# A layer-norm statistic as a row, an output slot by tiles, and matmuls in the waits, in a four-layer hybrid decoder

**Profiler page.** The page is one execution under the profiler, slowest core; times in us unless marked ns, Lnnn a source line. Parts: engine busy times, 40 slices in busy tenths (PEclk is TensorE's granted clock), DMA queues, the critical chain, the costliest instruction groups (busy, mean ns, idle before and its releaser), DMA issues.

```text
span 1561.1 us, 33329 instructions
## 1 busy us (share of the span) xinstructions
PE 1438.9 (92%) x12506; PEld 1310.9 (84%) x12506; DVE 969.4 (62%) x2096; ACT 727.4 (47%) x1414; POOL 609.9 (39%) x728
## 2 busy tenths in 40 slices
PE   8997989999999988878999999999998899799985
PEld 7996978888888866668989988988897699799885
DVE  5577562555564565536657877977977643646755
ACT  4676242444455344413445454544644422467721
POOL 4564532222212110156134544443544645256531
PEclk9998979999999998988789999999999799899987
DMA  5222343667667667522122323333432132223221
GB/s 158 77 73 56 89 122 116 191 198 233 205 211 224 213 204 213 155 68 67 34 70 71 109 75 110 109 86 85 112 109 86 57 107 86 79 72 87 72 59 58
DMA packets 282537, 179.72 MB, mean 115 GB/s; under 512 B 18906, under 2 KB 280826, under 8 KB 282376
## 3 DMA queue, kind: packets, MB, share of 16 engines
q1 hardware_dynamic: 282376, 177.58, 39.0%
HBM read 160.67 MB, written 16.86 MB: 114 GB/s over the span
## 4 chain that ended last, share of the span: by engine, by line
PE 57%; DVE 22%; ACT 7%; issue 7%; SPq 3%; POOL 3%; DMA 1%; DVEq 0%; ACTq 0%; POOLq 0%
PE proj L1839 8%; PE proj_lo L1839 7%; PE proj L198 6%; PE proj_lo L1070 5%; PE proj_lo L198 5%; PE proj L1070 4%; DVE conv L2341 3%; PE r L1081 3%; PE x L1165 2%; PE s L1126 2%; POOL w_low L173 1%; DVE m L2370 1%; DVE m L2386 1%; DVE h L686 1%; PE s L1093 1%
## 5 line engine op out<-in xcount | busy, mean ns | idle before, releaser
L173 POOL TENSOR_TENSOR w_low<-w_raw,w_high 128x256 fp32r<-128x256 f32 x608 | 528.0, 899 | 852.5 <-ACT w_high L164 852.5
L164 ACT ACTIVATE w_high<-w_raw 128x1024 fp32r<-128x1024 f32 x152 | 160.4, 1055 | 142.9 <-PE proj_lo L1839 51.1
L1839 PE MATMUL proj<-xh,w_high 128*128 128x288 f32 x440 | 137.9, 313 | 3.4 <-POOL w_low L173 2.2
L1839 PE MATMUL proj<-xh,w_low 128*128 128x288 f32 x440 | 132.6, 301 | 0.0
L1839 PE MATMUL proj<-xl,w_high 128*128 128x288 f32 x440 | 132.4, 301 | 0.0
L1839 PE MATMUL proj_lo<-xh,w_high 128*128 128x256 f32 x440 | 129.4, 294 | 0.0
L1839 PE MATMUL proj_lo<-xl,w_high 128*128 128x256 f32 x440 | 126.3, 287 | 0.0
L1839 PE MATMUL proj_lo<-xh,w_low 128*128 128x256 f32 x440 | 125.5, 285 | 0.0
L1839 PEld LDWEIGHTS proj_lo<-xh,w_high 128*128 128x128 f32 x440 | 85.5, 194 | 10.2 <-issue 10.2
L1839 PEld LDWEIGHTS proj<-xh,w_high 128*128 128x128 f32 x440 | 86.2, 196 | 7.3 <-POOL w_low L173 3.7
L1839 PEld LDWEIGHTS proj<-xh,w_low 128*128 128x128 f32 x440 | 86.0, 195 | 0.0
(11 more groups left out here) (487 smaller groups left out, 4350.6 us busy)
## 6 DMA issues: line engine op xcount, KB each, us to landing
k_pages<-in_cache_k SPq DMA_DIRECT2D x256, 128.0 KB, 2.7
v_pages<-in_cache_v SPq DMA_DIRECT2D x256, 128.0 KB, 2.4
w_raw<-in_c_in_w SPq DMA_DIRECT2D x48, 512.0 KB, 4.0
w_raw<-in_a_in_w SPq DMA_DIRECT2D x32, 512.0 KB, 3.9
w_raw<-in_b_in_w SPq DMA_DIRECT2D x32, 512.0 KB, 4.4
w_raw<-in_a_out_w SPq DMA_DIRECT2D x16, 512.0 KB, 4.1
st<-in_state_ssd_h SPq DMA_DIRECT2D x16, 512.0 KB, 5.1
out_ssd_h_sample<-st SPq DMA_DIRECT2D x16, 512.0 KB, 5.7
```

Source lines behind the costliest of these rows:

```text
L164: act.activation(k.wh[par][:], k.raw[par][:], ACT.Copy).then_inc(k.sem["w_hi"], 1)
L173: step = pool.tensor_tensor(k.wl[par][:, tiles, :], k.raw[par][:, tiles, :], k.wh[par][:, tiles, :], ALU.subtract)
L1839: mm = pe.matmul(out, w[par][:, i, :], x[:, i, cols], start=first and opens and i == 0 and n == 0, stop=last and i == KT - 1 and n == 2, s ...
```

**Old kernel.**

| what | value |
|---|---|
| time, median of 3 | 1559.03 us (1549.67 to 1560.87) |
| profiled execution | 1562.84 us, span 1561.1 us |
| mean granted TensorE clock | 0.940 |
| TensorE busy | 1438.9 us, 92% |
| VectorE, ScalarE, GpSimd busy | 969.4, 727.4, 609.9 us |
| chain that ended last | TensorE 57%, VectorE 22%, ScalarE 7%, issue 7% |

**Reference program.**

```python
def rglru_mixer(x, conv_buf, h0, in_w, conv_w, conv_b, r_w, r_b, i_w, i_b, lam, out_w):
    gate, u = jnp.split(x @ in_w, 2, axis=-1)
    u, new_buf = causal_dwconv(u, conv_buf, conv_w, conv_b)
    ...
    _, h = lax.associative_scan(combine, (a, bterm), axis=1)
    y = (h.astype(x.dtype) * jax.nn.silu(gate)) @ out_w
...
def layer_norm(x, g, b):
    mu = jnp.mean(xf, -1, keepdims=True)
    var = jnp.mean(jnp.square(xf - mu), -1, keepdims=True)
    return (xf - mu) * lax.rsqrt(var + EPS) * g + b
...
for i in range(DEPTH):
    ...                     # fp, fs: the mixer of layer i
    xp = layer_norm(DN_ALPHA * xp + fp, ln_g[i], ln_b[i])
    xs = layer_norm(DN_ALPHA * xs + fs, ln_g[i], ln_b[i])
```

**Patch.** Inner norms: two ones-matmuls per column part give the mean and mean square as rows (`r`, and `x` or `proj_lo`); ScalarE squares the mean, VectorE subtracts, and ScalarE takes exp(-0.5 ln(var + eps)) into `s`. The bias is added to `xT` by a separate pass, behind the tiles' `xh` (none in layer 0), and `xl` adds it itself. The next layer's second slot's high columns are multiplied two tiles behind the first slot. A layers: the second output slot's low columns go to bank `s` by tiles, and tile 6 is rounded ahead of the last square root. `keep_busy` puts matmuls whose results are not used into waits. In layer B's last stretch, GpSimd alternates the sums that rebuild x with the low parts of the weights.

```diff
+def multiply_new_x(pe, k, s, use, layer):
...
+    for i in range(KT):
+        pe.wait_ge(k.sem["x_tile"], KT * (layer - 1) + i + 1)
+        products(0, k.proj[:, 0, 0:T - HALF], i, slice(HALF, T))
+        mm = products(0, k.proj_lo[:, 0:HALF], i, slice(0, HALF))
+        if i == KT - 1:
+            mm.then_inc(k.sem["pe_slot"], 1)
+        if i >= NEXT_BEHIND:
+            next_high(i - NEXT_BEHIND)
+    for i in range(KT - NEXT_BEHIND, KT):
+        next_high(i)
...
+def keep_busy(pe, k, par, count, out=None):
+
+    for _ in range(count):
+        pe.matmul(k.proj[:, 1, :] if out is None else out, k.wh[par][:, 0, :], k.wh[par][:, 0:4, :].rearrange("p a n -> p (a n)"), start=True, stop=True)
...
# a_tensor
+    pe.wait_ge(sem["w_hi"], s0 + 17)
+    keep_busy(pe, k, 0, 5, k.x[:])
     gates(KT - 1)
...
-            cols, out = slice(0, HALF), k.proj_lo[:, 0:HALF]
+            cols, out = slice(0, HALF), second_low(k) if n else k.proj_lo[:, 0:HALF]
...
     for tiles in (range(KT - 3), (KT - 3,), (KT - 2,), (KT - 1,)):
-        pe.wait_ge(sem["a_rest"], KT * j + tiles[-1] + 1)
-        for n, high in ((0, True), (0, False), (1, True)):
+        n = KT * j + tiles[-1] + 1
+        if tiles[0]:
+            keep_busy(pe, k, 0, 3, k.x[:])
+            pe.wait_ge(sem["a_scan"], n)
+            keep_busy(pe, k, 0, 2, k.x[:])
+            pe.wait_ge(sem["a_high"], n)
+            keep_busy(pe, k, 0, 2, k.x[:])
+        pe.wait_ge(sem["a_rest"], n)
+        for n, high in ((0, True), (0, False), (1, True), (1, False)):
             out_part(n, high, tiles)
...
-    out_part(1, False, range(KT))
     out_tensor(pe, k, s0 + 16, u0 + 16, 3 * j, first=2)
     ln_tensor(pe, k, 3 * j)
+
+def second_low(k):
+    return k.s[:, 1, 0:HALF]
...
# b_pool: BACK_THEN_LOW = (1, 2, 4, 5, 6)
-        if i == 1:
-            low_parts(pool, k, SLOT_B + 34, 1)
-    low_parts(pool, k, SLOT_B + 35, 6)
+        if i in BACK_THEN_LOW:
+            low_parts(pool, k, SLOT_B + 34 + BACK_THEN_LOW.index(i), 1)
+    low_parts(pool, k, SLOT_B + 34 + len(BACK_THEN_LOW), 7 - len(BACK_THEN_LOW))
...
# ln_tensor, inner norms
+        for part, cols in enumerate(LN_PARTS):
...
+            pe.matmul(mean_row(k, part), k.ones_d[:], sums[0][:, cols], start=True, stop=True)
+            pe.matmul(square_row(k, part), k.ones_d[:], sums[1][:, cols], start=True, stop=True).then_inc(sem["ln_half"], 1)
+        pe.wait_ge(sem["w_hi"], {0: SLOT_B, 1: SLOT_C, 2: SLOT_A[1]}[layer] + 1)
+        keep_busy(pe, k, 0, 4)
+        pe.wait_ge(sem["ln_vrow"], 2 * layer + 2)
+        keep_busy(pe, k, 0, 3)
+        pe.wait_ge(sem["ln_irow"], 2 * layer + 2)
+        keep_busy(pe, k, 0, 5)
+        pe.wait_ge(sem["ln_x"], each + 1)
+        keep_busy(pe, k, 0, 4)
+        return
...
# ln_scalar, inner norms
+    for part, cols in enumerate(LN_PARTS):
+        squared_mean(part, cols)
+        inverse(part, cols)
...
     for i in range(KT):
         act.wait_ge(sem["ln_norm"], KT * layer + i + 1)
-        bias = k.par_m[:, i, 4 + layer:5 + layer]
-        act.activation(k.xh[:, i, :], k.xT[:, i, :], ACT.Identity, bias=bias)
-        act.activation(k.xT[:, i, :], k.xT[:, i, :], ACT.Identity, bias=bias).then_inc(sem["ln_x"], 1)
+        act.activation(k.xh[:, i, :], k.xT[:, i, :], ACT.Identity,
+                       bias=k.par_m[:, i, 4 + layer:5 + layer]).then_inc(sem["ln_x"], 1)
+        if i == 1:
+            split_high(act, k, s, s // 2, 1)
+        if i > 2:
+            kept(i - 3)
```

More of the change, by code:

```diff
@@ L136, in allocate @@
         tails_turned tails_read tails_out
-        out_high ln_pair ln_shift ln_sub ln_sq ln_sum ln_sqs ln_mean ln_var ln_sd ln_inv ln_rows ln_z ln_norm ln_x
+        out_high ln_pair ln_shift ln_sub ln_sq ln_sum ln_sqs ln_mean ln_var ln_sd ln_inv ln_half ln_log ln_kept ln_msq ln_vrow ln_irow ln_z ln_norm ln_x
         table_in b_params b_consts lam_in lam_exp r_done r_read0 r_read1 s_done s_read x_done x_read
@@ L215, in multiply_as_made, with products, next_high, multiply_low @@
     mm.then_inc(k.sem["pe_slot"], 1)
+NEXT_BEHIND = 2
 def multiply_new_x(pe, k, s, use, layer):
-    multiply_as_made(pe, k, s, use, k.xh, k.xl, "x_tile", [(KT * (layer - 1) + i + 1, (i,)) for i in range(KT)])
+    def products(par, out, i, cols):
+        for n, (w, m) in enumerate(((k.wh, k.xh), (k.wh, k.xl), (k.wl, k.xh))):
+            mm = pe.matmul(out, w[par][:, i, :], m[:, i, cols], start=i == 0 and n == 0, stop=i == KT - 1 and n == 2)
+        return mm
+    def next_high(i):
+        if i == 0:
+            pe.wait_ge(k.sem["w_lo"], s + 3)
+            pe.wait_ge(k.sem["p_evac1"], use // 2)
+        products(1, k.proj[:, 1, 0:T - HALF], i, slice(HALF, T))
+    pe.wait_ge(k.sem["w_lo"], s + 2)
+    pe.wait_ge(k.sem["p_evac0"], use // 2)
+    pe.wait_ge(k.sem["s_evac"], use)
+    for i in range(KT):
[8 more added lines that the diff above has]
+        next_high(i)
+def multiply_low(pe, k, par, use):
+    pe.wait_ge(k.sem["s_evac"], use)
+    for i in range(KT):
+        for n, (w, m) in enumerate(((k.wh, k.xh), (k.wh, k.xl), (k.wl, k.xh))):
+            mm = pe.matmul(k.proj_lo[:, 0:HALF], w[par][:, i, :], m[:, i, 0:HALF], start=i == 0 and n == 0, stop=i == KT - 1 and n == 2)
+    mm.then_inc(k.sem["pe_slot"], 1)
+def keep_busy(pe, k, par, count, out=None):
+    for _ in range(count):
+        pe.matmul(k.proj[:, 1, :] if out is None else out, k.wh[par][:, 0, :], k.wh[par][:, 0:4, :].rearrange("p a n -> p (a n)"), start=True, stop=True)
 def await_slot(eng, k, s):
@@ L501, in a_tensor @@
                           (lambda mm: gates(i - 1)) if i else None)
-        multiply_slot(pe, k, s0 + 2 * i + 1, 1, u0 + 2 * i + 1, u0 // 2 + i, 1, k.xh, k.xl)
+        if i == 0 and j:
+            multiply_low(pe, k, 1, u0 + 1)
+        else:
+            multiply_slot(pe, k, s0 + 2 * i + 1, 1, u0 + 2 * i + 1, u0 // 2 + i, 1, k.xh, k.xl)
+    pe.wait_ge(sem["w_hi"], s0 + 17)
+    keep_busy(pe, k, 0, 5, k.x[:])
     gates(KT - 1)
@@ L514, in out_part @@
                 pe.wait_ge(sem[f"p_evac{n}"], (u0 + 16) // 2)
+            elif n:
+                pe.wait_ge(sem["ti_ready"], KT * j + KT)
             else:
-                pe.wait_ge(sem["s_evac"], u0 + 16 + n)
+                pe.wait_ge(sem["s_evac"], u0 + 16)
         for i in tiles:
@@ L621, in a_scalar @@
             decay(i - 1)
+            if i == KT:
+                high(KT - 2)
             if i - 1 in ROOTS:
@@ L626, in a_scalar @@
             split(2 * i + 3)
-    high(KT - 2)
     high(KT - 1)
@@ L1017, in b_sync @@
         load_slot(sp, k, s0 + 40 + h, h, nxt[h])
+BACK_THEN_LOW = (1, 2, 4, 5, 6)
 def b_pool(pool, k, chain):
@@ L1234, in b_tensor @@
             multiply_new_x(pe, k, s0, u0, 1)
-        elif p.slot is not None:
+        elif p.slot is not None and p.slot > 1:
             slot_half(p.slot, True)
@@ L1848, in time_steps @@
         pe.wait_ge(sem["c_params"], 64)
+        pe.wait_ge(sem["ln_kept"], x_kept(2))
         for c in range(QB):
@@ L2053, in c_tensor @@
             else:
-                slot_part(at, True, n % 2, n % 2, at, x)
+                if at > 1:
+                    slot_part(at, True, n % 2, n % 2, at, x)
                 if units:
@@ L2518, in evacuate @@
         chain(dve.scalar_tensor_tensor(x[:, cols], x[:, cols], ALPHA, k.cc[:, cols], ALU.mult, ALU.add))
+    dve.wait_ge(sem["ln_kept"], x_kept(2))
     for m in range(KT):
@@ L2552, with mean_row, square_row @@
 SHIFT_TILES = 2
+LN_PARTS = (slice(HALF, T), slice(0, HALF))
+def mean_row(k, part):
+    return k.r[:, part, 0:LN_PARTS[part].stop - LN_PARTS[part].start]
+def square_row(k, part):
+    bank = k.proj_lo if part else k.x
+    return bank[:, 0:LN_PARTS[part].stop - LN_PARTS[part].start]
 def row_of(bank):
@@ L2626, in ln_tensor @@
     sums = k.xsum, k.sqsum[layer]
+    if not last:
+        for part, cols in enumerate(LN_PARTS):
+            pe.wait_ge(sem["ln_sum"], each + KT - 1 + part)
+            pe.wait_ge(sem["ln_sqs"], each + KT - 1 + part)
+            pe.matmul(mean_row(k, part), k.ones_d[:], sums[0][:, cols], start=True, stop=True)
[9 more added lines that the diff above has]
+        return
     def by_token(c):
@@ L2633, in by_token @@
                 mm = pe.matmul(k.x[:, at:at + 1], t[:, c * P:(c + 1) * P], k.ones_d[:, 0:1], start=True, stop=True)
-            elif not last:
-                mm = pe.matmul(k.x[:, at:at + 1], t[:, T - P:T], k.ones_d[:, 0:1], start=True, stop=True)
             else:
@@ L2639, in by_token @@
         return mm
-    for part, chunks, cols in ((1, (2, 3, 4), slice(HALF, SEQ)), (2, (0, 1), slice(0, HALF))):
+    for part, chunks in ((1, (2, 3, 4)), (2, (0, 1))):
         pe.wait_ge(sem["ln_sum"], each + KT - 2 + part)
@@ L2645, in ln_tensor @@
             mm = by_token(c)
[L2646 to L2649, removed]
     mm.then_inc(sem["ln_mean"], 1)
[L2651 to L2659, removed]
+    turn_tile(pe, k, KT - 1, range(CH))
 def square_tile(act, k, layer, m):
```

(90 more changed lines are left out.)

**Estimate beforehand.** TensorE was taken as busy nearly throughout, with gains only at seams where it waits: 16 us at norms, 8 at A ends, 4 at B's end, 28 less 2 for late fillers, giving 1533 us, from 1518 to 1549.

**After the run.** Change in run time: -1.1%.

| | before | after |
|---|---|---|
| median | 1557.99 us (1549.67 to 1560.87, 4 runs) | 1540.36 us (1535.85 to 1543.18, 4 runs) |
| ratio, 95% interval | | 0.9888 (0.9864 to 0.9912) |
| profiled execution, span | 1562.84, 1561.1 us | 1540.92, 1539.2 us |
| mean granted clock | 0.940 | 0.965 |

The account below looks back on a forecast made before the run.

Parts of the forecast that it names:

- The step "4.5 us": Norm between layers 0 and 1: remaining VectorE work ends 4.5 us earlier; the next slot's further 2.5 us counted as lost.
- The norm into C, 7 us: Norm between layers B and C: 4.5 us from the shorter chain plus some 2.5 us of the next slot's high half.
- into the last A layer, 4.5 us: Norm behind layer C: VectorE work ends 4.5 us earlier; a further 2.5 us lost because the next slot waits for weights.
- The A ends, 4 us each: End of each A layer: low half fits by tiles into 9.25 us idle; next slot's weights limit gain to about 4 us.
- "4 of the 5.4 us": End of layer B: alternating sums and weight splits should return 4 of the 5.4 us TensorE waited there.
- "I take 2 off for fillers that run late": Matmuls filling waits: 2 us deducted from the 28 us sum because some fillers would run late.
- The feared overrun: A ends: fillers overrun idle time and delay gates, while ScalarE's passes delay weights: about 1565 us; chance of slower 0.04.

**Why the prediction was right in its range and too high in its gain.**

The forecast was 1533 us, between 1518 and 1549, from a gain of 26 us; the kernel took 1540.4 us, 17.6 less than the 1558.0 before, so 68% of the gain came. The largest single cause of the gain that the runs showed is GpSimd's order of work at the end of layer B: with the old order put back alone the kernel took 1548.5 us, 8.1 more (6.4 by the ratios to the kernel before), and the stretch of the output projection 38.15 us instead of 31.20. Behind it stand, between the two traces, the norms into layer C and into the last A layer, 5.9 us and 5.4 - 2.2 us, the start of layer C, 4.2 us, and the two A ends, 2.4 and 1.3 us; without the fillers the kernel took 1545.6 us, 5.3 more. The missing part is mainly one term, the first norm: forecast at 4.5 us, it won 4.9 us up to layer B's second slot and lost 7.7 in the six slots behind, because of the order in SyncE's queue.

It is in part luck that the sum came within 8 us of the time. By the two traces the first norm falls 7.4 us short of the forecast and the A ends 4.3, while the end of B gave 3.0 us more, and the start of C 4.2 us that no term named.

- *The step "4.5 us" at the norm between layers 0 and 1, failed.* The forecast followed TensorE, VectorE and the weight buffers, and left out SyncE's queue, which issues the loads of weights and pages. The chain itself came near the forecast: from the last sums to the first scaled tile it took 4.9 us instead of 8.9, and to the last `xl` 19.9 instead of 23.1, 3.2 us less where 4.5 were forecast. TensorE came out of that norm and the two slots behind it 7.3 us earlier than before (221.74 against 229.05 us) and was 0.35 us late at the end of layer B's eighth slot. The reason is an order on ScalarE and what stands behind it in the queue. The change rounds B's second weight slot behind the second new tile; the load of the fourth slot waits for that buffer, and key and value pages are issued behind that load. This load left at 207.94 us after and 207.88 before. From there SyncE worked without a wait to the second set of key pages, at 260.59 us, much of it reading the numbers of pages from their table. TensorE's wait for these pages grew from 2.0 to 5.3 us, it waited 2.0 us for low parts of weight slots (the rest that GpSimd makes), and for none before, and behind the wait the same 71 matmuls took 11.11 us at a granted clock of 0.78, against 8.90 at 1.00 before. With that rounding put ahead of the statistics, nothing else, the load left at 204.41 us, norm and first slots took 75.98 us instead of 80.71, and the kernel 1534.5 us (ratio to before 0.9836, 0.9795 to 0.9877). That is about what was forecast, but by other terms, and the interval still overlaps that of the kernel after (0.9864 to 0.9912). With the old norms in place of the new ones and their fillers, the rest changed, it took 1543.3 us, 2.9 more, which doesn't separate the two. In the traces the first norm costs 6.7 us up to layer B's output projection, and the other two bring 9.4; the start of C, 4.1 us longer with the old norms, is not in this sum, because it took from 101.0 to 106.9 us with the new ones.
- *The norm into C, 7 us, and into the last A layer, 4.5 us: right in kind.* 5.9 and 3.2 us came, and with the old norms put back these places took 6.1 and 3.3 us more. At the second, 2.2 us of 5.4 were given back by the weights of the slot behind, as the forecast had said of that seam: TensorE waited 1.9 us there for a low part, and for none before.
- *The A ends, 4 us each: right in kind, too large.* With the low columns in a bank of their own, the second output slot ends 8.0 us earlier (153.16 instead of 161.17 us). The weights behind it, which the forecast had named as the limit, took back more than it allowed: the next slot waited 3.0 us for its low part, and in a second profile, with the clock at 1.00 throughout, a later slot 1.8 us more; before, no slot there waited. The slots from the third on end 2.4 us earlier, not 4. At the last A end low parts came late too, 4.1 us of waits against none, and 1.3 us stayed. This is read from the traces; no run isolated it.
- *The end of B, "4 of the 5.4 us": too small.* Before, GpSimd did six sums in 8.40 us ahead of the second low part, which began at 692.21 us; after, it began at 685.59. All of the 5.4 us of waiting went, and TensorE's own time in the stretch fell as well, from 32.87 us at a granted clock of 0.96 to 31.20 at 1.00, together 7.0 us. With the old order put back it was 32.79 us at 0.96 again.
- *"I take 2 off for fillers that run late", wrong in sign.* Without any filler the kernel takes 1545.6 us (1544.75 to 1547.01), above all ten runs of the kernel with them (1535.85 to 1543.91), though the two ratios' intervals, 0.9889 to 0.9948 and 0.9864 to 0.9912, overlap a little. The gain isn't where the fillers stand: at a clock of 0.80 without them and 0.93 with them the first norm lasts 25.74 and 25.77 us, because TensorE waits there for VectorE's tiles (7.0 us of it without fillers). The feared overrun did not come: the first A end took 64.02 us with them and 64.50 without. The largest differences in the traces lie where no filler stands: the start of C took 103.58 us without them, 101.10 and 102.24 in two profiles with them, and most of layer B 415.12, 413.97 and 413.11 us. With fillers ahead of layer C alone the kernel took 1544.6 us and C's start 103.87, so the ones there don't explain it. Where they help is not settled.

**What to carry to other kernels.**

When a chain is made shorter, look at what else is issued in order behind a step that moved within it: here a weight split put behind two tiles held back the page loads of a layer, and putting it ahead of the statistics was worth 4.7 us of trace. Count the issuing engine's own work too: most of what stood behind the held load was the reading of page numbers. Cut both traces at the ends of the same pieces of work and subtract; a gain that vanishes between two cuts names the place of the new wait. Raising the matmul clock in a stretch that other engines time didn't shorten that stretch here, and a lower clock cost nothing where the next slot's weights came late anyway.

**What the runs showed of the hardware.**

The granted clock of C's start was 0.89 before, and 0.93, 0.93, 0.92, 0.90, 0.90 and 0.87 in six profiles with the new norm ahead of it: 106.93 us at 0.87 with the earlier rounding against 101.10 at 0.93, a spread of several microseconds that no edit there explains.
